# First four cached key tiles transposed between the projection products; query transposes woven into the first compression product

## The edit

Tiles 0 and 1 are transposed after the products `win` and `gate`, `kT` and tiles 2 and 3 after `q0`. The unrotated query transposes, the tile of the prompt (8), the rotated query transposes and tiles 4 to 7 are woven into the first compression product, five transposes between two steps. ScalarE and VectorE each evict two of the four tiles 0 to 3, as before, and now also two each of tiles 4 to 7, which ScalarE evicted alone. The buffer of the transposed gates moves, as its old place now takes tile 0.

```diff
 plan():
+        if c == "win":
+            item("xk", 0, 0)
+        if c == "gate":
+            item("xk", 0, 1)
         if c == "q0":
             item("gateT")
+            for s in range(2):
+                item("kT", s)
+            item("xk", 0, 2)
+            item("xk", 0, 3)
+    for r in range(NR):
+        item("qT", 0, r)
+    item("xk", 0, 8)
+    for r in range(NR):
+        item("qT", 1, r)
...
-        gateT = XKA[:, 0:TOK]
+        gateT = HXA[:, 0:TOK]
 TensorE:
             for name in ("cmp", "sel", "win"):
                 token_major(name, [(name, "p"), (name, "s")])
+            cached_tile(0)
             split_product(("gate", 0), ...)
+            cached_tile(1)
             token_major("q0", [("q0", "p"), ("q0", "s")])
...
+            pe.wait_ge(sem("k_rotated"), 1)
+            (transposes of kT 0 and 1)
+            cached_tile(2)
+            cached_tile(3)
             token_major("q1", [("q1", "p"), ("q1", "s")])
...
+            def queries_and_tiles():
+                yield from queries_t(0)
+                yield from cmp_tiles(1)
+                yield from queries_t(1)
+                yield from cmp_tiles(2)
...
-            cmp_hidden(0, cmp_tiles(1, 2), 3)
+            cmp_hidden(0, queries_and_tiles(), 5)
 ScalarE:
+            cmp_rows(0, 0)            # after the evictions of win
...
+                    cmp_rows(0, 2)    # after those of gateT and kT, ahead of q1
...
             for rot in range(2):
                 if rot:
-                    cmp_rows(0, 0)
-                    cmp_rows(0, 2)
+                    act.wait_ge(sem("q_rotated"), 1)
+                    cmp_rows(1, 0)
...
-            for j in range(4):
-                cmp_rows(2, j)
+            cmp_rows(2, 0)
+            cmp_rows(2, 2)
 VectorE:
             rotate(ksw...).then_inc(sem("k_rotated"), 1)
+            cmp_rows(0, 1)
             lo.upto(splits[("q0", 1)])
...
             lo.upto(DVE_SPLITS)
+            cmp_rows(0, 3)
             full(dve, ("qT", 0, NR - 1))
             rotate(qtok, NH).then_inc(sem("q_rotated"), 1)
-            cmp_rows(0, 1)
-            cmp_rows(0, 3)
             dve.wait_ge(sem("q_rotated"), 1)
             pe_column(0)
+            dve.wait_ge(sem("t_stored"), 1)
+            cmp_rows(2, 1)
+            cmp_rows(2, 3)
```

More of the change, by code:

```diff
@@ L177, in tiles @@
             item("xk", CGROUPS[x][0], n)
-    item("xk", 0, 3)
-    for x in (1, 2, 3, 4):
+    for x in (2, 3, 4):
         tiles(x)
@@ L771, in _ @@
             last.then_inc(psum_full, 1)
[L772 to L784, removed]
             def cmp_transpose(kv, n):
@@ L799, in cmp_transpose, with cached_tile @@
                 yield
+            def cached_tile(n):
+                for _ in cmp_transpose(0, n):
+                    pass
+            for name in ("cmp", "sel", "win"):
+                token_major(name, [(name, "p"), (name, "s")])
+            cached_tile(0)
+            split_product(("gate", 0), open_item(("gate", "p")), range(KT), OPH, OPL, nothing, True, True,
+                          cols=24).then_inc(psum_full, 1)
+            cached_tile(1)
+            token_major("q0", [("q0", "p"), ("q0", "s")])
+            ps = open_item(("gateT",))
+            evac(pe, ("gate", "p"))
+            for tt in range(QT + 1):
+                at, n = token_tiles(tt)
+                last = tr(ps[0:n, tt * 24:(tt + 1) * 24], gateT[0:24, at:at + n], ident[0:24, 0:24])
+            last.then_inc(psum_full, 1)
+            pe.wait_ge(sem("k_rotated"), 1)
+            for s in range(2):
+                ps = open_item(("kT", s))
+                for tt in range(QT + 1):
+                    at, n = token_tiles(tt)
+                    last = tr(ps[:, at:at + n], ksw[0:n, tt, s, :], ident[0:n, 0:n])
+                last.then_inc(psum_full, 1)
+            cached_tile(2)
+            cached_tile(3)
+            token_major("q1", [("q1", "p"), ("q1", "s")])
             def cmp_hidden_steps(x):
@@ L835, in cmp_tiles, with queries_t @@
                         yield from cmp_transpose(CGROUPS[x][0], n)
[L837 to L854, removed]
-                for r in range(NR):
+            def queries_t(rot):
+                for r in range(NR):
+                    if r == 0:
+                        if rot:
+                            pe.wait_ge(sem("q_rotated"), 1)
+                        else:
+                            evac(pe, ("q1", "s"))
+                            evac(pe, ("q0", "s"))
+                            evac(pe, ("q1", "p"))
+                            evac(pe, ("q0", "p"))
                     ps = open_item(("qT", rot, r))
@@ L859, in _ @@
                         last = tr(ps[:, at:at + n], qtok[0:n, tt, r * GW:(r + 1) * GW], ident[0:n, 0:n])
+                        if tt < QT:
+                            yield
                     last.then_inc(psum_full, 1)
+                    yield
+            def queries_and_tiles():
[3 more added lines that the diff above has]
+                yield from cmp_tiles(2)
             def cmp_out(kv, g4):
@@ L895, in _ @@
             pe.wait_ge(sem("w2_in"), 32)
-            for _ in cmp_transpose(0, 3):
-                pass
-            cmp_hidden(0, cmp_tiles(1, 2), 3)
+            cmp_hidden(0, queries_and_tiles(), 5)
             cmp_hidden(1)
@@ L1723, in _, with cmp_rows @@
             act.wait_ge(sem("cleared"), 3)
+            def cmp_rows(x, j):
+                kv, g4 = CGROUPS[x]
+                rows = P if g4 < 2 else SEQ // 8
+                key = ("xk", kv, group_tiles(kv, g4)[j])
+                full(act, key)
+                if g4 < 2:
+                    dst = block_rows(x).rearrange("p (m b g s) -> p m b g s", m=4, b=4, g=NG)[:, :, j]
+                else:
+                    dst = block_rows(x).rearrange("p (m g s) -> p m g s", m=4, g=3)
+                from_ = slot(key)[:, 0:8 * rows].rearrange("p (m a s) -> p m a s", m=4, a=2)
+                for g in range(NG):
+                    for e in range(2):
+                        ins = fn(dst[e * HD:(e + 1) * HD, :, g, :], from_[g * HD:(g + 1) * HD, :, e, :], COPY)
+                        if g and e:
+                            ins.then_inc(freed(key), 1)
+                        else:
+                            step(ins)
             for name, dst in (("cmp", None), ("sel", 0), ("win", 1)):
@@ L1764, in _ @@
                        scale=-1.0).then_inc(freed(key), 1)
[L1765 to L1784, removed]
+                    for s in range(2):
+                        copy_out(("kT", s), kT[:, s, :], slot(("kT", s))[:, 0:TOK])
+                    cmp_rows(0, 2)
             for rot in range(2):
                 if rot:
-                    cmp_rows(0, 0)
-                    cmp_rows(0, 2)
+                    act.wait_ge(sem("q_rotated"), 1)
+                    cmp_rows(1, 0)
                 for r in range(NR):
@@ L1811, in cmp_result @@
                              slot(key)[0:nb, 0:cnt * GW].rearrange("p (b n) -> p b n", b=cnt))
-            cmp_rows(1, 0)
             act.wait_ge(sem("t_stored"), 1)
-            for j in range(4):
-                cmp_rows(2, j)
+            cmp_rows(2, 0)
+            cmp_rows(2, 2)
             cmp_rows(3, 0)
@@ L2269, in _ @@
             rotate(ksw.rearrange("p t s d -> p t (s d)"), 4).then_inc(sem("k_rotated"), 1)
[L2270 to L2279, removed]
             def cmp_rows(x, j):
@@ L2294, in cmp_rows @@
                             step(ins)
+            cmp_rows(0, 1)
+            lo.upto(splits[("q0", 1)])
+            lo.upto(splits[("q1", 0)])
+            evac(dve, ("gateT",))
+            for g in (gates[:, 0:QT, :], gates[0:NSMP, QT, :]):
+                step(ts(g, g, 1.0, None, ALU.add))
+                step(v.reciprocal(g, g))
+            dve.sem_inc(sem("gates_done"), 1)
+            lo.upto(DVE_SPLITS)
+            cmp_rows(0, 3)
+            full(dve, ("qT", 0, NR - 1))
+            rotate(qtok, NH).then_inc(sem("q_rotated"), 1)
             def pe_column(kv):
```

## The program it belongs to

```python
h @ w_in                          # 512 prompt rows and 32 sample rows: q, gate, cmp, sel, win, ...
ksp = rope(kvs(ksp, T), pos_p)    # rotary on selected and window keys, and on the queries
kwp = rope(kvs(kwp, T), pos_p)
# compressed branch: blocks of 32 tokens, stride 16, of the cached keys (values alike)
hidden = gelu((block + cmp_pe).reshape(-1) @ cmp_w1)
kc = hidden @ cmp_w2
```

## Baseline

| | before |
|---|---|
| time, median of 3 | 1206.81 us (1206.16 to 1208.61) |
| span of the profiled execution | 1208.4 us |
| TensorE busy | 1152.2 us, 95% |
| VectorE busy | 563.7 us, 47% |
| ScalarE busy | 451.5 us, 37% |
| GpSimd busy | 351.3 us, 29% |
| chain that ended last | TensorE 85%, VectorE 7%, ScalarE 3%, issue 2%, DMA 1% |

### Profiler output for the unedited kernel

How to read it: one execution, slowest core, us unless ns; L and a number is a source line. 1 busy time by engine, 2 the same in 40 slices (tenths; PEclk the granted TensorE clock), 3 DMA queues, 4 the chain that set the end, 5 groups by cost and what they waited for, 6 DMA issues and landing times.

```text
span 1208.4 us, 20692 instructions
## 1 busy us (share of the span) xinstructions
PE 1152.2 (95%) x8995; PEld 1028.9 (85%) x8995; DVE 563.7 (47%) x773; ACT 451.5 (37%) x755; POOL 351.3 (29%) x222
## 2 busy tenths in 40 slices
PE   5998899989899999999999998999999999999997
PEld 3997454456789999889889886999999999999997
DVE  4412145688245664566640343764444444422332
ACT  6424355577443115221442333233333333321111
POOL 0232110210233253234023200444444444434441
PEclk9999899999999999889999999999999999999999
DMA  5342340420615151213573236223232322222221
GB/s 181 127 142 80 96 122 1 139 72 1 220 62 177 52 175 53 79 53 123 208 252 133 105 140 244 71 78 98 78 98 80 96 83 92 88 79 97 82 76 74
DMA packets 91393, 130.13 MB, mean 108 GB/s; under 512 B 6676, under 2 KB 78728, under 8 KB 89000
## 3 DMA queue, kind: packets, MB, share of 16 engines
q1 hardware_dynamic: 83448, 101.71, 25.9%
q0 software_dynamic: 7856, 27.11, 6.7%
HBM read 120.38 MB, written 12.59 MB: 110 GB/s over the span
## 4 chain that ended last, share of the span: by engine, by line
PE 85%; DVE 7%; ACT 3%; issue 2%; DMA 1%; SPq 0%; DVEq 0%; ACTq 0%
PE ring L733 46%; PE hold L819 6%; PE ring L707 5%; PE ring L1213 2%; PE ring L1128 2%; PE ring L1227 2%; PE ring L1412 1%; PE ring L794 1%; PE ring L914 1%; PE ring L1361 1%; PE ring L1475 1%; PE ring L717 1%; DVE weight_lo L626 1%; PE ring L925 1%; PE hold L945 1%
## 5 line engine op out<-in xcount | busy, mean ns | idle before, releaser
L626 POOL TENSOR_TENSOR weight_lo<-w_ring,weight_hi 128x1024 fp32r<-128x1024 f32 (+1 forms) x108 | 264.1, 2446 | 557.8 <-ACT weight_hi L1680 557.7
L1680 ACT ACTIVATE weight_hi<-w_ring 128x1024 fp32r<-128x1024 f32 (+1 forms) x135 | 140.3, 1040 | 387.7 <-PE ring L733 325.6
L733 PE MATMUL ring<-operand_hi,weight_hi 128*128 128x272 f32 (+1 forms) x1056 | 219.3, 289 | 0.5 <-ACT arena L1984 0.3
L733 PE MATMUL ring<-operand_lo,weight_hi 128*128 128x272 f32 (+1 forms) x1056 | 218.8, 288 | 0.0
L733 PE MATMUL ring<-operand_hi,weight_lo 128*128 128x272 f32 (+1 forms) x1056 | 217.7, 287 | 0.0
L733 PEld LDWEIGHTS ring<-operand_hi,weight_hi 128*128 128x128 f32 (+1 forms) x1056 | 164.6, 187 | 4.1 <-issue 2.8
L733 PEld LDWEIGHTS ring<-operand_lo,weight_hi 128*128 128x128 f32 (+1 forms) x1056 | 164.6, 187 | 0.4
L733 PEld LDWEIGHTS ring<-operand_hi,weight_lo 128*128 128x128 f32 (+1 forms) x1056 | 164.6, 186 | 0.4
L1660 ACT ACTIVATE arena<-ring 128x1024 f32<-128x1024 f32 (+9 forms) x85 | 61.3, 728 | 99.9 <-PE ring L733 56.8
L819 PE MATMUL hold<-arena,w_ring 128*128 128x504 f32 (+1 forms) x192 | 78.8, 531 | 4.2 <-DVE arena L2290 3.0
L2783 DVE TENSOR_TENSOR x_res<-x_res,ring 128x544 f32<-128x544 f32 x24 | 17.3, 720 | 119.8 <-PE ring L733 119.5
(11 more groups left out here) (441 smaller groups left out, 2201.6 us busy)
## 6 DMA issues: line engine op xcount, KB each, us to landing
w_ring<-in_w_in SPq DMA_DIRECT2D x13, 1024.0 KB, 5.4
w_ring<-in_ffn_w_gate SPq DMA_DIRECT2D x11, 1024.0 KB, 5.3
w_ring<-in_ffn_w_up SPq DMA_DIRECT2D x11, 1024.0 KB, 5.3
w_ring<-in_ffn_w_down SPq DMA_DIRECT2D x8, 1024.0 KB, 5.1
arena<-in_cache_mem_k SPq DMA_DIRECT2D x6, 1024.0 KB, 7.3
arena<-in_cache_mem_v SPq DMA_DIRECT2D x5, 1024.0 KB, 12.1
w_ring<-in_ca_wk SPq DMA_DIRECT2D x4, 1024.0 KB, 5.2
w_ring<-in_ca_wv SPq DMA_DIRECT2D x4, 1024.0 KB, 5.1
```

Of the source, the lines that this page charges most:

```text
L626: self.ops.tensor_tensor(half_of(WL, self.x, kk, cols), w, half_of(WH, self.x, kk, cols).bitcast(F32), ALU.subtract).then_inc(sem("weights ...
L733: last = mm(ps[0:cols, hf * 512:hf * 512 + HALF], half_of((WH, WL)[pw], x, KT, cols)[:, i, :], (xh, xl)[px][:, k, hf * HALF:(hf + 1) * HAL ...
L1680: fn(half_of(WH, y, kk, cols), w, COPY).then_inc(sem("weights_hi"), 1)
```

## On the chip

Change in run time: -0.83%.

The changed kernel takes 1199.37 us (median of six, 1194.17 to 1201.74) against 1207.71 us before (median of six, 1201.79 to 1212.21). The ratio is 0.9917 with an interval of 0.9888 to 0.9947: 8.3 us are gone. Timed once more among the experiments it took 1200.70 against 1207.15 us, 0.9942 (0.9904 to 0.9980), 6.5 us.

What follows compares the result with a forecast made beforehand. TensorE was taken to set the end where the change acts, idle for PSUM slots and losing clock. Gains of 5.4 + 4.4 + 2.7 us less 1.5 made 11 us: 1196 us, 8 times in 10 between 1192.5 and 1203.5.

Steps and rivals of the forecast that it cites:

- The waits: TensorE from 104 to 123 us: 5.4 us idle waiting for PSUM slots goes; 1.5 us stays (rotation 1, key transposes about 0.5).
- The wait of 1.59 us: TensorE's wait for VectorE's copies, placed before the rotated query transposes.
- The clock: TensorE at full clock: 27.04 busy us of the second stretch about 4.4 shorter, 5.5 busy us after 114.64 some 2.7.
- The 2.7 us: Full-clock gain on the 5.5 busy us of TensorE after 114.64 us.
- The sum in this stretch: Where the change acts: 5.4 + 4.4 + 2.7 us gained, 1.5 given back, so 11 us.
- The later stages shift whole: Stages behind the changed stretch are bound by TensorE and should shift whole.
- The way to the other side: Transposes and waits ahead of q1 lower the clock: some 9 us under q1, 5 woven; 1209 us; slower overall 0.06.

## Looking back

### Why the prediction was right, and where a step missed

The forecast was 1196 us, 11 us less, in a range of 1192.5 to 1203.5; the kernel took 1199.4 us, 8.3 us less. The main cause of the gain is that TensorE no longer stops between the last projection and the compression products: this takes away about 6 us of waits and, since those waits lowered TensorE's clock, about 5 us of half clock. From the end of the projection `win` to the third group of tiles TensorE needed 81.0 us before and 69.5 us after. With the waits of the kernel before filled by 48 matmuls whose results are thrown away, nothing else changed, the same stretch took 75.7 us at full clock, and the kernel 1204.64 against 1208.71 us.

- **The waits, 5.4 us less 1.5 that stay, so 3.9.** Right in kind, too small in size: 6.2 us measured (75.7 to 69.5). The rotation left a wait of 0.25 us, not 1 us, and the key transposes 0.33 us, not 0.5 us. Besides, at full clock TensorE reaches the places where it waits earlier, while the evictions keep their time, so the waits grow: in the run with filled waits the added matmuls and the one wait left, 0.52 us, took 6.6 us together. (The wait of 1.59 us that the prediction put before the rotated query transposes stood within them, behind the first five.)
- **The clock, 4.4 + 2.7 us.** Right in kind, too large in size: 5.3 us measured. The 2.7 us were for the transposes ahead of the first product, and these were paced by evictions as much as by the clock. With the waits filled the first product came 51.4 us after the end of `win`, against 52.8 us before, so only 1.4 us of the clock's cost lay there, and 3.9 us behind it.
- **The sum in this stretch, 11 us.** Measured 11.5 us. That it fits so well is luck: one term was 2.3 us too small and the other 1.8 us too large.
- **The later stages shift whole.** This step failed. Their work did shift whole: at equal clock the two stages behind took 75.34 and 85.90 us before and after alike. But their clock didn't stay as it was. In the first profile of the kernel after it was 0.96 and 0.98 there, where it had been 0.98 and 1.00, and 2.5 us went. Of the 11.5 us, 8.3 and 6.5 us arrive in the two comparisons. The mean clocks point the same way. The stretch before holds about 17 us of half clock (0.79 over 18.5 us and 0.84 over 28 us) and the one after none, which alone would raise the mean clock of the kernel from 0.984 (47 executions) to 0.991; it rose to 0.989 (13 executions). With the waits filled it also rose to 0.989 only. So some 5 us more of half clock seem to fall elsewhere, an estimate, worth 2 to 3 us. Only one trace of the kernel before was kept: that its stretch holds 17 us in every execution isn't shown, nor is what would lower the clock behind the change.
- **The way to the other side, 1209 us.** It needed the clock to fall under q1 because of 4 us of transposes and small waits ahead of it. (Its terms, some 9 and 5 us on top of 1196, add up to 1210.) The clock didn't fall: from 68 to 111 us the granted clock is 1.00 with TensorE busy for 42.67 of 43.00 us. A bare pause of 5.87 us ahead of the first compression product did bring half clock: its first two products came at 1.82 us, not 0.90, and the stretch took 8.1 us more, of which 2.2 us are the clock's. The Trainium skill (TensorE: Matmul & The Clock Gate, HAM oscillation — how this bites in real kernels) describes the same for waits for a transfer: the wait lets the clock gate close, and the next group of matmuls starts at half rate. The trace of the pause agrees. The Trainium skill (TensorE: Matmul & The Clock Gate, Terms) puts the cost of throttled time at that time times the share of pulses withheld, here a half. By that, the 6.9 us of half clock in the pause run would cost 3.5 us, an estimate; the run shows 2.2 us, as 2.5 us of it lay in the pause, where half clock costs nothing.

Neither half of the change brings a gain alone that the times can show. With the tiles moved but the queries left in a row the kernel took 1209.15 against 1208.71 us; with the queries woven but the tiles left in a row, 1207.11 against 1208.71 us. The stretch itself was 3.7 and 5.1 us shorter than before, against 11.5 us for both halves together. Each leaves a wait of 3.1 to 3.2 us beside a row of transposes, and the clock falls again: with the queries woven alone it is 0.92 from the first compression product to that of the third group of tiles, where the full change has 1.00. With ScalarE alone evicting tiles 4 to 7 the kernel took 1201.62 us, against 1200.70 us for the full change beside it, and the stretch was as short, 69.5 us: the sharing brought nothing that shows.

### What to carry to other kernels

Look for rows of small work where TensorE waits for evictions, and weave them between long products: the wait goes, and the half clock that it brings to the products behind it goes too. Price the clock only over time in which TensorE is the one that others wait for; half clock within waits, or where evictions set the pace, costs little. Move all of such a row: what is left of it here kept a wait of about 3 us and brought back 6.4 to 7.8 us in the stretch. And look at the clock of the later stages too, since a gain in one stretch need not arrive whole.

### What the runs showed of the hardware

- Filling TensorE's waits with useless matmuls made a kernel faster by 0.3% (ratio 0.9970, 0.9947 to 0.9993), because the granted clock stayed at 1.00 where it had been 0.79 and 0.84.
- Transposes broken only by such matmuls ran at full clock from 102.75 to 120.34 us, so a row of transposes doesn't by itself have to bring half clock.
- A bare pause of 5.87 us behind dense products brought about 6.9 us of half clock, 2.5 us of it in the pause and 4.4 us under the products behind it, and without one transpose in the pause.
- The time of one kernel differs by over 1% from one execution to the next, and the mean granted clock goes with it: over 25 executions of the kernel before it was 0.979 at 1216.1 us and 0.992 at 1201.6 us. One profile shows where half clock fell in that execution, not where it always falls.
